# Moving projection work between the steps of two software-pipelined attentions

**Trace summary.** The page is one execution under the profiler, slowest core; times in us unless marked ns, Lnnn a source line. Parts: engine busy times, 40 slices in busy tenths (PEclk is TensorE's granted clock), DMA queues, the critical chain, the costliest instruction groups (busy, mean ns, idle before and its releaser), DMA issues.

```text
span 1898.8 us, 24374 instructions
## 1 busy us (share of the span) xinstructions
PE 1803.0 (95%) x9977; PEld 1065.3 (56%) x9977; DVE 774.5 (41%) x1574; ACT 382.0 (20%) x810; POOL 110.7 (6%) x126
## 2 busy tenths in 40 slices
PE   7999999999999999989999899977999999999993
PEld 3344555688888888545556684453444444444441
DVE  3376864464436444354434542142222222222223
ACT  3334645200000001134532320010111111111110
POOL 0000000000000000100032130000000000000002
PEclk9999999999999999989999999977999999999997
DMA  4521122221222222321111112624999999999994
GB/s 167 117 61 45 46 88 89 92 92 46 88 89 89 89 89 89 101 89 45 45 45 45 45 59 89 265 89 164 387 398 391 390 395 386 385 401 395 395 403 152
DMA packets 83826, 329.21 MB, mean 173 GB/s; under 512 B 7895, under 2 KB 9044, under 8 KB 75564
## 3 DMA queue, kind: packets, MB, share of 16 engines
q1 hardware_dynamic: 71964, 287.45, 39.8%
q0 software_dynamic: 7632, 26.11, 4.9%
q10 hardware_dynamic: 4160, 14.68, 1.9%
HBM read 305.41 MB, written 22.81 MB: 173 GB/s over the span
## 4 chain that ended last, share of the span: by engine, by line
PE 93%; DVE 3%; issue 1%; DMA 1%; ACT 1%; POOL 0%; SPq 0%; POOLq 0%; DVEq 0%; ACTq 0%
PE ps L1363 12%; PE ps L982 10%; PE ps L1026 10%; PE ps L854 8%; PE ps L1121 6%; PE ps L1371 6%; PE ps L1391 6%; PE ps L890 6%; PE ps L1268 4%; PE ps L1398 3%; PE ps L850 3%; PE ps L1306 3%; PE ps L934 2%; PE ps L1132 1%; PE ps L1353 1%; PE ps L908 1%
## 5 line engine op out<-in xcount | busy, mean ns | idle before, releaser
L1363 PE MATMUL ps<-W,yT 128*64 128x512 f32 x1024 | 228.2, 598 | 1.1 <-DVE yT L2569 1.1
L854 PE MATMUL ps<-hT,W 128*128 128x512 f32 (+1 forms) x336 | 150.5, 600 | 1.3 <-DVE hT L1852 1.3
L1363 PEld LDWEIGHTS ps<-W,yT 128*64 128x64 f32 x1024 | 71.0, 138 | 143.1 <-issue 141.7
L1121 PE MATMUL ps<-hT,W 128*128 128x512 f32 x272 | 121.5, 601 | 0.7 <-ACT gb L1629 0.7
L1371 PE MATMUL ps<-W,yT 128*32 128x256 f32 x2048 | 117.1, 381 | 0.0
L1391 PE MATMUL ps<-W,yT 128*64 128x512 f32 x512 | 116.9, 599 | 0.0
L2595 DVE COPY mix<-ps 32x256 f32<-32x256 f32 x128 | 53.9, 421 | 153.7 <-PE ps L1398 152.4
L854 PEld LDWEIGHTS ps<-hT,W 128*128 128x128 f32 (+1 forms) x336 | 61.9, 190 | 76.4 <-issue 74.5
L2576 DVE TENSOR_TENSOR yT<-yT,ps 64x512 f32<-64x512 f32 x32 | 22.1, 691 | 189.8 <-ACT yT L1784 189.8
L1371 PEld LDWEIGHTS ps<-W,yT 128*32 128x32 f32 x2048 | 63.3, 110 | 64.4 <-issue 26.0
L982 PE MATMUL ps<-yT,cbuf 128*128 128x256 f32 x384 | 85.6, 379 | 2.4 <-issue 2.4
(11 more groups left out here) (407 smaller groups left out, 2616.1 us busy)
## 6 DMA issues: line engine op xcount, KB each, us to landing
W<-in_w_expert_gate SPq DMA_DIRECT2D x32, 2048.0 KB, 15.0
W<-in_w_expert_up SPq DMA_DIRECT2D x32, 2048.0 KB, 20.0
W<-in_w_expert_down SPq DMA_DIRECT2D x32, 2048.0 KB, 20.5
W<-in_w_in SPq DMA_DIRECT2D x16, 2048.0 KB, 7.7
W<-in_w_up SPq DMA_DIRECT2D x8, 2048.0 KB, 8.2
W<-in_w_down SPq DMA_DIRECT2D x8, 2048.0 KB, 7.8
y_scratch<-mix ACTq DMA_DIRECT2D x32, 384.0 KB, 9.1
W<-in_w_out SPq DMA_DIRECT2D x4, 2048.0 KB, 7.8
```

The lines of the kernel that those rows point to most:

```text
L854: ins = pe.matmul(ps[0:n, bank, :], wv[:, k, j * P:j * P + n], hT[:, k, :], start=(k == 0), stop=(k == KT - 1))
L1121: ins = pe.matmul(ps[:, bank, :], wv[:, k, j * P:(j + 1) * P], hT[:, k, :], start=(k == 0), stop=(k == KT - 1))
L1363: ins = pe.matmul(ps[64 * part:64 * part + 64, 2, :], xsT[:, x_slot, k, 0:64], wviews[s][part][:, k, :], start=(k == 0), stop=(k == KT - 1))
```

**Timings so far.**

- median of 3 runs: 1900.61 us (1899.9 to 1902.32)
- profiled execution: 1900.61 us, span 1898.8 us, mean granted clock 0.976
- TensorE busy: 1803.0 us, 95% of the span
- VectorE, ScalarE, GpSimd busy: 774.5, 382.0, 110.7 us
- chain that ended last: 93% TensorE, 3% VectorE, 1% each of DMA, ScalarE and "issue"
- first attention: from about 156 to 345 us of the span
- window attention: from about 841 to 981 us of the span

**Reference program.**

```python
# first block: h = rmsnorm(x); proj = h @ w_in; then
q_a, k_a = apply_rope(q_a), apply_rope(k_a)          # topk attention, 8 heads of 64
q1, q2, k1, k2 = (apply_rope(t) for t in (...))      # diff attention, 4 heads, two maps each
o_a = dsa_attention(q_a, k_a, v_a, q_i, k_i, w_i)    # softmax over the 128 best causal keys
p = probs(q1, k1f) - lam * probs(q2, k2f)            # causal softmaxes
o = jnp.einsum('bhqs,bshe->bqhe', p, vf)
...
# second block: proj = h @ w_in; then
scores = jnp.einsum('bnqkgd,bnskd->bkgnqs', qb, kw)  # blocks of 128 queries, 3 blocks of keys
scores = jnp.where(valid, scores + bias, NEG_INF)
probs = jax.nn.softmax(jnp.concatenate([scores, sink_col], axis=-1), axis=-1)[..., :-1]
out = jnp.einsum('bkgnqs,bnskd->bnqkgd', probs, vw)
# beside it: conv + silu of q and k, and a gate, for an mLSTM that comes after
```

**Patch.** It has two parts. In the first attention the first group that used to run beside it (the first of the four q groups of the topk heads) runs ahead of it; steps 0 and 15 then have no half group beside them, the q and k groups take steps 1 to 14, and step 16 waits for all of these groups at once, where steps 16 to 19 waited for one more each. In the window attention TensorE turns the probabilities one step after their scores instead of two, after the new scores instead of before them, and multiplies with the values one step earlier too; ScalarE copies the turned probabilities after the exponentials of its step, and VectorE divides a finished tile by its sums before it works on a projection instead of after it.

```diff
--- before.py
+++ after.py
@@ -360,7 +360,7 @@
         G1 += [("rope", ASIDE, c, qdT[:, c, :]) for c in range(1, 4)]
         G1 += [("rope", 2, c, kdT[:, c, :]) for c in range(4)]
         G1 += [("val", 3, i, vd[:, i, :]) for i in range(NT)]
-        BESIDE1 = len(G1)
+        BESIDE1 = len(G1) + 1
         for chunk, dst in ((4, qaT), (5, kaT)):
             G1 += [("rope", chunk, c, dst[:, c, :]) for c in range(4)]
         G1 += [("val", 6, i, va[:, i, :]) for i in range(NT)]
@@ -372,7 +372,9 @@
             return sum(G1[n][0] in kinds for n in range(g + 1))
 
         def piece(a):
-            return (BESIDE1 + a // 2, a % 2) if a < 24 else None
+            if 1 <= a < 15:
+                return BESIDE1 + (a - 1) // 2, (a - 1) % 2
+            return (BESIDE1 + 7 + (a - 16) // 2, a % 2) if 16 <= a < 24 else None
 
         def group_over(a):
             return piece(a)[0] if a >= 0 and piece(a) and piece(a)[1] else None
@@ -941,8 +943,8 @@
             for a in range(N_STEPS + 3):
                 if 0 <= a - 2 < N_STEPS:
                     turn_probs(STEPS[a - 2])
-                if N_DIFF <= a < N_DIFF + 4:
-                    pe.wait_ge(rope_done, 18 + a - N_DIFF)
+                if a == N_DIFF:
+                    pe.wait_ge(rope_done, 21)
                 if a < N_STEPS:
                     scores(STEPS[a])
                 if 0 <= a - 3:
@@ -1214,12 +1216,12 @@
                         ins.then_inc(pv_done, 1)
 
                 for a in range(len(PAIRS) + 3):
-                    if 0 <= a - 2 < len(PAIRS):
-                        turn_probs(a - 2)
                     if a < len(PAIRS):
                         scores(a)
-                    if 0 <= a - 3 < len(PAIRS):
-                        values(a - 3)
+                    if 0 <= a - 1 < len(PAIRS):
+                        turn_probs(a - 1)
+                    if 0 <= a - 2 < len(PAIRS):
+                        values(a - 2)
                     if a == 0:
                         norm_sums()
                     for n in beside(a):
@@ -1691,12 +1693,12 @@
                         act.activation(ptb[:, u % 2, 0:w], ps[:, 2 + u % 2, 0:w], ACT.Copy).then_inc(pt_ready, 1)
 
                 for a in range(len(PAIRS) + 3):
-                    if 0 <= a - 2 < len(PAIRS):
-                        take_turned(a - 2)
                     if a < len(PAIRS):
                         exps(a)
                     if a == 0:
                         head_std(5)
+                    if 0 <= a - 1 < len(PAIRS):
+                        take_turned(a - 1)
                     for n in beside(a):
                         dense(n)
 
@@ -2336,11 +2338,11 @@
                         scores(a)
                     if a == 0:
                         head_norm(5)
+                    if a >= 3 and PAIRS[a - 3][1]["last"]:
+                        outputs(PAIRS[a - 3][1])
                     if a:
                         for n in beside(a - 1):
                             dense(n)
-                    if a >= 3 and PAIRS[a - 3][1]["last"]:
-                        outputs(PAIRS[a - 3][1])
 
             window_pairs()
             dve.wait_ge(em_ready, 1)
```

**Estimate beforehand.** The prediction took TensorE to bound both attentions, with no work removed from it, so it summed idle time and clock: +4.0 +3.5 +1 −1.5 = +7, giving 1907.6 us, range 1902.5 to 1911.5.

**Effect.** Change in run time: +0.9%.

The changed kernel takes 1919.02 us (median of 4 runs, 1917.29 to 1920.25) against 1901.33 us for the kernel before on the same chip. The ratio is 1.009, with a 95% interval of 1.0078 to 1.0102: 17.7 us slower, where 7 were forecast.

What follows compares the result with a forecast made beforehand.

Steps and rivals of the forecast that it cites:

- Step 0 of the first attention: First attention's start: TensorE idles some 4.7 us while VectorE ends the moved rope group before masking; net +4.0 us.
- The way to the other side: First attention: VectorE masks step 0 early, no stall; window attention saves 3 us; about 1897 us; chance of faster 0.07.
- The half clock behind that wait: First attention, behind step 0's stall: TensorE runs for a while at half clock, +3.5 us in the sum.
- Step 16: First attention: step 16 waits for the last rope group, about 4.5 us after its product, partly covered: +1 us.
- The first attention as a whole: First attention: its terms +4.0, +3.5 and +1 together, forecast at +8.5 us.
- The window attention: Window attention: step 0's 4.4 us wait stays, four waits on turned probabilities mostly go, last turn moves beside a projection: −1.5 us.

**Why the prediction missed its range.**

**The main cause.** Behind steps that have no projection beside them, TensorE now waits for another engine, and in the trace of the change it ran for a while at a granted clock of 0.50 behind each of the four new long waits. In the profiled run of the change the four new long waits took 4.4, 3.3, 3.0 and 2.0 us, and the half clock behind them 1.7, 1.7, 3.0 and 1.7 us more, 20.8 us in all. Some 4 us of savings in the same two stages leave the 16.8 us by which these grew, of 18.8 between the spans of the two traces and 17.7 between the medians. Three of the four waits were taken away by edits: with half a group put back beside step 0 of the first attention the first wait was gone, and the ratio to the kernel before fell from 1.009 to 1.0047; with two pairs of Silus moved on ScalarE both long waits of the window attention were gone, and it fell from 1.009 to 1.004. The wait of 3.3 us at step 16 shrank to 0.7 us, with 0.7 more a step later, when it was taken apart again, but the ratio of that run, 1.0076 (1.0055 to 1.0098), is not clear of 1.009.

**Step 0 of the first attention: right.** It was forecast that the scores of step 1 would wait until VectorE had ended the moved rope group, for 4.7 us (the terms as given, 4.5 + 0.9 less 0.5, add up to 4.9). The trace has 4.41 us, released by VectorE's mask, and with half a group beside step 0 the wait was gone and the clock stayed at 1.00. The way to the other side that the prediction named, VectorE masking early, didn't happen.

**The half clock behind that wait: right in kind, unsure in size.** The sum has +3.5 for it; the one case before, 7.00 us at a granted clock of 0.50, makes that much by the estimate above, length times missing share. No run shows 3.5 us behind the stall of step 0: by the same estimate it was 1.7 us in the profiled run of the change (6.01 us at 0.72) and 3.3 us with the first attention's change alone (7.50 us at 0.56), behind the same 4.4 us of idle time. These two kernels have the same first attention, so the traces show a spread behind one and the same stall.

**Step 16: the term was mis-sized.** Forecast was +1 us, because the prediction took the wait for the last rope group as mostly covered. It was 3.3 us, and 1.7 us of half clock that the prediction left out altogether. With scores, values and turns done, TensorE had nothing until ScalarE's swap and VectorE's rope were through, and VectorE masked step 15 and finished a top-k step ahead of the rope. With the wait taken apart again (1916.56 us, ratio 1.0076), steps 16 and 17 waited 1.4 us together, and the clock didn't fall there.

The first attention as a whole was forecast at +8.5 us; changed alone it measured a ratio of 1.0047, about 9 us, and +10.4 us in the trace with both parts. So the misses there nearly cancelled, which was luck.

**The window attention: the step that failed.** The prediction had it save 1.5 us: the small waits on turned probabilities go, nothing new comes. Changed alone it cost 4.6 us (ratio 1.0024, 1.001 to 1.0037), and in the trace with both parts its stage grew by 6.4 us: the waits on turned probabilities went from 1.5 to 5.4 us, and half clock came behind them. The prediction counted the waits that the old order had, and did not ask what the probabilities of the last step wait for now that they are turned one step after their scores. Of the five steps without a projection, three show no long wait at the next turn (0.35 us at most), and two do, 3.0 and 2.0 us: those in which ScalarE had just been given two Silus. They take 1.34 us, and a table load of 1.28 us stands on each side, 3.9 us in all ahead of the exponentials. The kernel before ran the same Silus in the same steps, but turned probabilities that were a step older, and waited 0.8 us at most. With the Silus moved behind projections whose next step has one beside it, the waits fell from 5.4 to 0.4 us, and the window attention's change with that move became 0.9983 of the kernel before (0.9973 to 0.9992). So what stood in the reordering's way was the order of ScalarE's work. Whether the reordering saves the forecast 1.5 us by itself is not shown, as the kernel before was not run with the Silus alone moved, and its own longest wait at a turn stood behind two Silus as well.

The table loads are a real cost in the trace: each takes 1.28 us. At both Silu pairs the first activation starts 0.01 to 0.02 us after a load ends, and the load 0.01 to 0.02 us after the activation ahead of it, so this trace has nothing beside the 1.28 us, and the 3.9 us above go by that.

**What stays open.** The two parts measured alone make about 9 + 4.6 us of the 17.7; the intervals leave room for the rest, so no effect of one part on the other is shown. The experts' loop, which the change does not touch, took 1.6 us more by its trace (562.5 us against 560.9), and as much with either part alone. The traces put it on the clock: over its first 17.1 us the granted clock was 0.82 where it was 0.92 before, 1.7 us. With both parts and step 16's wait taken apart the loop took 561.0 us, at 0.91, so the loss does not come with the change each time; what sets it is not shown. About 2.2 us of small savings in the window stage were not traced to single rows.

**What to carry to other kernels.**

In the two software pipelines here the projections that fill the steps hid the other engines' work: without its half group step 0 of the first attention was followed by a wait of 4.4 us, with half a group by none. Before moving one, list the steps left empty, and for each the longest chain on every other engine that must end ahead of the next step, including work that is there for something else, such as two Silus with their table loads, 3.9 us here. The window attention's pipeline, made one step shorter, turned such work from hidden into waited for: 5.4 us of waits where there were 1.5. Count a stall of TensorE with the half clock that may follow it: here stalls of 2.0 to 4.4 us cost 1.7 to 3.5 us more by the estimate from the granted clock, which for the shorter ones is about as much as the stall itself, and a stall of 2.0 us cost nothing more in one run.

**What the runs showed of the hardware that was not expected.**

The clock fell behind shorter waits than the 4.4 us of the earlier trace rows, but not behind each: behind the wait of 3.3 us at step 16 the granted clock was 0.74 over 6.50 us in the changed kernel. Behind the wait of 3.0 us the granted clock was 0.75 over 12.0 us in the changed kernel, and 0.72 over 12.4 us with the window attention changed alone. Behind the wait of 2.0 us it was 0.83 over the next 10.1 us in the changed kernel, and 1.00 over the 12 us around the same wait in the run with step 16's wait taken apart. Three waits of 0.3 to 0.7 us in steps 16 and 17 of that run left it at 1.00. Behind one and the same stall of 4.4 us the loss was 1.7 us in the changed kernel (0.72 over 6.01 us) and 3.3 us with the first attention changed alone (0.56 over 7.50 us).
